# Rotary scores over all 128 rows with zero-padded keys, and a later wait for the cache rows, in a hybrid streaming encoder step

## The chip, the cores and the metric

The kernel runs on one core of one Trainium2 chip. The metric is the device time of one execution in microseconds (us); less is better. Engines are named as in the profile: TensorE (PE, with its weight loads as PEld), VectorE (DVE), ScalarE (ACT), GpSimd (POOL), and SyncE (SP), which only issues DMAs.

## What is computed

The reference is one inference step of a two-layer encoder for 256 prompt frames and 32 sample frames (288 columns in the kernel). Layer 0 mixes tokens with a gated recurrence beside multi-head latent attention; layer 1 with a pooling mixer; both layers then run cross-attention into 256 memory tokens and an MLP. The change touches the latent attention alone. It has 8 heads, each query and key of a head having 128 columns without position and 64 rotary columns; the rotary key is shared by all heads:

```python
def mla_attention(q_nope, q_pe, ckv, kpe, q_pos, w_uk, w_uv):
    q_lat = jnp.einsum('bqhn,chn->bqhc', q_nope, w_uk)
    scale = (QK_NOPE + QK_ROPE) ** -0.5
    k_chunk = jnp.arange(ckv.shape[1]) // CHUNK
    ...
        s = jnp.einsum('bqhc,bkc->bhqk', ql, ckv) + jnp.einsum('bqhr,bkr->bhqk', qp, kpe)
        s = s.astype(F32) * scale
        mask = k_chunk[None, :] <= (qpos // CHUNK)[:, None]
        s = jnp.where(mask[None, None], s, -jnp.inf)
        p = jax.nn.softmax(s, axis=-1).astype(ckv.dtype)
        return jnp.einsum('bhqk,bkc->bqhc', p, ckv)
```

The 256 prompt queries see the 256 prompt keys under a block mask; the 32 sample queries see 128 stored keys and their own 32.

## The kernel before

Each engine has its own program, written out by hand, and the engines meet through semaphores. All the weights stream through four slots of SBUF (RAW): SP loads a chunk when the slot has been used, VectorE splits it into a high and a low part (WH, L1391, and WL, L1393), and TensorE multiplies with three products (L226 to L228). The attention stage has the weights it needs by then; its own order is this.

**Preparation.** VectorE ends the scan of the recurrence (L1484), clears the padding of the latent keys CKT (L1489), splits the chunks of the query weights (phase "uq") and normalises the latent keys (L1494). POOL starts from the end of the scan too: two small copies (L1315, L1316), then the products GT (L1317, L1318), and after ScalarE's copy of it the low part XL (L1320). ScalarE copies the stored cache keys out of PSUM into CKT (L987) and KP (L989), and the queries into QN and QP (L994, L995). QP holds two heads in each of its four tiles: the even head's 64 rotary rows in partitions 0 to 63, the odd head's in 64 to 127. KP holds the one rotary key twice, once in each half. The rotation is done on VectorE for both halves at once (L1505 to L1511); its end is counted in the semaphore "roped". TensorE then makes the keys KN of all heads and the values VV, which ScalarE copies out (L1021, L1027).

**The cache rows.** TensorE transposes the new latent and rotary keys (L606, L607) into PSUM banks 0 to 2, ScalarE copies them to OST (L1031), signals "cacheT_out" and issues four stores. TensorE waits for cacheT_out before it starts the attention, since the value sums write banks 0 and 1.

**The attention units.** There are ten: eight heads of the prompt ("p") and two groups of four heads of the sample ("s"). Three steps of TensorE belong to each, and a chain on VectorE and ScalarE between them:

- scores (mla_scores): for a prompt head two query tiles, each with a product over 128 rows (L621) and one over the 64 rotary rows of the head's half (L622), into one of banks 4 to 6. For a sample group four heads, with the same two products of 32 columns into four 32-row strips of the bank (L629, L630).
- VectorE copies the scores with the mask to SM (L1528, L1530), takes the maximum (L1532, L1533); ScalarE exponentiates (L1044), after loading its table once; VectorE normalises (L1540, L1542).
- turn (mla_turn): TensorE transposes the probabilities into bank 7 (L643); ScalarE copies them to PT (L1054).
- sum (mla_sum): TensorE multiplies values and probabilities (L659, L665, L667) into bank 0 or 1; ScalarE and VectorE take the high and low part (L1063, L1398).

TensorE runs scores two units ahead: scores 0, 1, then for each unit n: scores n + 2, turn n, sum n - 1. VectorE's order is maximum n + 1, normalise n, low part n - 2; the maximum of unit n waits for turn n - 2, which reads the same one of two SM buffers. Every product in fp32 shows in the trace as two weight loads and two matmuls; the text calls them a pair. After the last sum the output projection "wout" begins, whose first chunk is already split, and POOL fetches the memory tokens for cross-attention. There, L704 is the transpose of the memory keys, and L716 a score product of the sample queries (32 columns, 128 rows).

Of the kernel before, what the change touches and what calls it, by code (L numbers as in the profile page):

```python
# [13 lines left out]
D, TP, TS, T = 2048, 256, 32, 288  # L14
P = 128
NK = D // P
DEPTH, NMEM, FF, PAST = 2, 256, 8192, 128
LW, LT = 1024, 8
QL, KVL, ROPE, HEADS = 512, 256, 64, 8
IN_COLS = 2 * LW + QL + KVL + ROPE  # L20
KEYS = TP + PAST + TS
# [20 lines left out]
def build(nc, a, o):  # L42
    f32, f32r = mybir.dt.float32, mybir.dt.float32r
    ALU, ACT, AX = mybir.AluOpType, mybir.ActivationFunctionType, mybir.AxisListType
# [22 lines left out]
    def area(name, shape, off, dt=f32):  # L67
        n = 4
        for s in shape[1:]:
            n *= s  # L70
        assert off % 32 == 0 and off + n <= 72 * KB, name
        return sb(name, shape, at_area + off, dt)
# [10 lines left out]
    RS = sb("RS", [P, T], lay["RS"])  # L83
# [39 lines left out]
    CQH = area("CQH", [P, 4, T], 47616, f32r)  # L123
    CQL = area("CQL", [P, 4, T], 52224, f32r)
    KP = area("KP", [P, KEYS], 56832)
    CPN = area("CPN", [P, KVL + 2 * ROPE], 58496)
    CQ = area("CQ", [P, 4, T], 61056)
    QP = area("QP", [P, HEADS // 2, T], 61056)
    CKV = area("CKV", [P, 2, T], 65664)
    KPE = area("KPE", [P, T], 67968)  # L130
# [28 lines left out]
    ps = nc.alloc_psum_tensor("ps", [P, 8, 512], f32)  # L159
# [24 lines left out]
    def sem(name):  # L184
        which, _, what = name.rpartition("_")
        if which in KIND_OF:
            name = f"{KIND_OF[which]}_{what}"
        if name not in S:
            S[name] = nc.alloc_semaphore(name)
        return S[name]  # L190
# [135 lines left out]
    def _(pe):  # L326
# [218 lines left out]
        for n in range(4):  # L545
            h = (c0 + n) % SLOTS
# [27 lines left out]
        h = c0 % SLOTS  # L574
# [25 lines left out]
            last.then_inc(sem("v_mm") if n < 7 else chunk_used, 1)  # L600

        pe.wait_ge(sem("v_out"), 8)
        pe.wait_ge(sem("roped"), 3)
        for t, (c, rows) in enumerate(((0, 128), (128, 128), (384, 32))):
            for k in range(2):
                nc.tensor.transpose(ps[0:rows, t, k * P:k * P + P], CKT[:, k, c:c + rows], ID)  # L606
# [4 lines left out]
        def mla_scores(n):  # L611
            kind, h = MLA_UNITS[n]
            bank = 4 + n % 3
            if n >= 3:
                pe.wait_ge(sem("mla_sm"), n - 2)
            if kind == "p":
                for t in range(2):
                    q = slice(t * P, (t + 1) * P)
                    po = 64 * (h % 2)
                    out = ps[:, bank, t * 256:(t + 1) * 256]  # L620
                    nc.tensor.matmul(out, QN[:, h, q], KN[:, h, 0:TP], start=True, stop=False)  # L621
                    last = nc.tensor.matmul(out, QP[po:po + 64, h // 2, q], KP[po:po + 64, 0:TP], start=False,  # L622
                                            stop=True)
            else:
                for j in range(4):
                    hh = 4 * h + j
                    po = 64 * (hh % 2)
                    out = ps[32 * j:32 * j + 32, bank, 0:PAST + TS]
                    nc.tensor.matmul(out, QN[:, hh, TP:T], KN[:, hh, TP:KEYS], start=True, stop=False)  # L629
                    last = nc.tensor.matmul(out, QP[po:po + 64, hh // 2, TP:T], KP[po:po + 64, TP:KEYS],  # L630
                                            start=False, stop=True)
            last.then_inc(sem("mla_s"), 1)

        def mla_turn(n):
            kind, h = MLA_UNITS[n]
            pe.wait_ge(sem("mla_p"), n + 1)
            if n >= 1:
                pe.wait_ge(sem("mla_pt"), n)
            sm = SM[n % 2]
            if kind == "p":  # L640
                for t in range(2):
                    for k in range(2):
                        last = nc.tensor.transpose(ps[:, 7, k * 256 + t * P:k * 256 + t * P + P],  # L643
                                                   sm[:, t * 256 + k * P:t * 256 + k * P + P], ID)
            else:
                nc.tensor.transpose(ps[:, 7, 0:P], sm[:, 0:P], ID)
                last = nc.tensor.transpose(ps[0:TS, 7, P:2 * P], sm[:, P:P + TS], ID)
            last.then_inc(sem("mla_t"), 1)
# [19 lines left out]
                                            pt[0:TS, P + 32 * j:P + 32 * j + 32], start=False, stop=True)  # L668
            last.then_inc(sem("mla_o"), 1)

        pe.wait_ge(sem("cacheT_out"), 1)
        NU = len(MLA_UNITS)
        mla_scores(0)
        mla_scores(1)
        for n in range(NU):
            if n + 2 < NU:
                mla_scores(n + 2)
            mla_turn(n)
            if n >= 1:
                mla_sum(n - 1)  # L680
        mla_sum(NU - 1)
# [186 lines left out]
    def _(act):  # L868
# [92 lines left out]
        for m in range(LT):  # L961
# [24 lines left out]
        act.wait_ge(sem("ck_zero"), 1)  # L986
        A(CKT[:, :, TP:TP + PAST], ps[:, 6, 0:2 * P].rearrange("p (k n) -> p k n", k=2), ACT.Copy  # L987
          ).then_inc(sem("pastT_out"), 1)
        A(KP[:, TP:TP + PAST], ps[:, 6, 2 * P:3 * P], ACT.Copy).then_inc(sem("pastT_out"), 1)  # L989

        def queries_out(n):
            act.wait_ge(chunk_used, PHASES["uq"] + n + 1)
# [384 lines left out]
    def _(dve):  # L1377
# [108 lines left out]
                                        col(P_H0 + m), ALU.mult, ALU.add)  # L1486
        last.then_inc(sem("scanned"), 1)
        dve.wait_ge(sem("scanned"), 1)
        V.memset(CKT[:, :, KEYS:512], 0.0).then_inc(sem("ck_zero"), 1)  # L1489
        split(PHASES["uq"], 1, n=4 * 384)  # L1490
        latent_root(2, RELU[:, 0, :])
# [15 lines left out]
        V.tensor_tensor(KPE[:, :], KPE[:, :], COS, ALU.mult)  # L1507
        chain(V.tensor_tensor(QP[:, :, :], QP[:, :, :], bc(COS, 4), ALU.mult))
        V.tensor_tensor(QP[:, :, :], QP[:, :, :], SQM[:, :, :], ALU.add).then_inc(sem("roped"), 1)
        V.tensor_tensor(KP[:, 0:TP], KPE[:, 0:TP], RS[:, 0:TP], ALU.add).then_inc(sem("roped"), 1)  # L1510
        V.tensor_tensor(KP[:, TP + PAST:KEYS], KPE[:, TP:T], RS[:, TP:T], ALU.add).then_inc(sem("roped"), 1)  # L1511
        split(PHASES["uk"], 1)
        split(PHASES["uv"], 1)

# [456 lines left out]
```

## Time and profile before

| | us |
|---|---|
| three runs | 3099.81, 3100.34, 3111.71 |
| median | 3100.34 |
| span of the profiled execution | 3096.8 |
| TensorE busy, matmuls | 2991.3 (97%) |
| VectorE busy | 1919.3 (62%) |
| ScalarE busy | 422.5 (14%) |
| POOL busy | 58.3 (2%) |
| TensorE's share of the chain that ended last | 92% |

The span runs from the first to the last instruction of one profiled execution, whose own device time isn't recorded apart; the median of the runs lies 3.5 us above the span. Times in the rows are us from the start of the span. The profile calls a matmul busy from its start to its modelled end, so a busy TensorE may still have gaps between what it streams; the weight-load rows (PEld) and the chain, which counts from end to end, show them. The granted clock is in parts of full speed: 1.00 is 2.4 GHz and 0.50 is 1.2 GHz.

### The profile page before, as it was taken

Reading aid. Unit: us, or ns where it says so; the run is one execution under the profiler, and the core shown is the slowest. Engines: PE = TensorE matmul, PEld = TensorE weight load, DVE = VectorE, ACT = ScalarE, POOL = GpSimd, SP = SyncE. Lnnn points to the kernel's source line nnn. Section 1 sums busy time; section 2 is a strip of 40 time slices with the busy share of each in tenths; the row PEclk is TensorE's granted clock in tenths of the full one; section 3 lists DMA queues with packets and bytes.
Section 4 is the critical chain, followed back from the end, with each engine's and each line's share of the span. In section 5 each row is a group of like instructions: output and inputs, shape, how many; then the busy total and the mean of one; then the engine's idle time right before and its main releaser. Section 6 shows DMA issues by size and latency. Waiting matters only on the chain.

```text
span 3096.8 us, 46862 instructions
## 1 busy us (share of the span) xinstructions
PE 2991.3 (97%) x20364; PEld 2831.6 (91%) x20364; DVE 1919.3 (62%) x1467; ACT 422.5 (14%) x744; POOL 58.3 (2%) x54
## 2 busy tenths in 40 slices
PE   7999999899999999999999998999999999999998
PEld 6888899689979899999999996898899999999997
DVE  5666666658637766555555568735866555566475
ACT  2000003221120211000110004211121000011001
POOL 0000000100000000000000001000000000000000
PEclk9999999899999999999999998999999999999999
DMA  6666654234444455555555452453455555555452
GB/s 225 216 212 222 213 191 128 96 109 150 150 136 137 135 163 164 166 168 159 167 166 163 150 164 87 150 163 118 141 155 167 167 163 163 163 163 164 149 165 98
DMA packets 432717, 489.46 MB, mean 158 GB/s; under 512 B 16801, under 2 KB 388279, under 8 KB 431223
## 3 DMA queue, kind: packets, MB, share of 16 engines
q1 hardware_dynamic: 421344, 453.01, 47.0%
q0 software_dynamic: 4432, 18.15, 1.7%
q10 hardware_dynamic: 6836, 16.73, 1.5%
q8 instruction: 86, 1.41, 0.2%
q14 instruction: 19, 0.16, 0.0%
HBM read 476.47 MB, written 11.40 MB: 158 GB/s over the span
## 4 chain that ended last, share of the span: by engine, by line
PE 92%; DVE 5%; ACT 1%; DMA 1%; issue 0%; ACTq 0%; DVEq 0%
PE ps L228 25%; PE ps L226 25%; PE ps L227 25%; PE ps L379 4%; PE ps L380 4%; PE ps L381 4%; PE ps L725 1%; PE ps L749 1%; DVE X L1706 1%; DVE WL L1393 1%; DVE X L1700 1%; DVE XL L1398 1%; PE ps L430 0%; PE ps L716 0%; PE ps L622 0%; DMA RAW<-in_xa_wk 0%
## 5 line engine op out<-in xcount | busy, mean ns | idle before, releaser
L226 PE MATMUL ps<-XH,WH 128*128 128x288 f32 x3760 | 1114.7, 296 | 30.0 <-DVE XL L1398 23.1
L228 PE MATMUL ps<-XH,WL 128*128 128x288 f32 x3760 | 1112.7, 296 | 0.0
L227 PE MATMUL ps<-XL,WH 128*128 128x288 f32 x3760 | 1112.7, 296 | 0.0
L1393 DVE TENSOR_TENSOR WL<-RAW,WH 128x2048 fp32r<-128x2048 f32 x433 | 995.3, 2299 | 14.8
L226 PEld LDWEIGHTS ps<-XH,WH 128*128 128x128 f32 x3760 | 708.6, 188 | 40.2 <-DVE XL L1398 20.6
L227 PEld LDWEIGHTS ps<-XL,WH 128*128 128x128 f32 x3760 | 708.8, 189 | 0.6
L228 PEld LDWEIGHTS ps<-XH,WL 128*128 128x128 f32 x3760 | 708.9, 189 | 0.0
L1391 DVE CAST WH<-RAW 128x2048 fp32r<-128x2048 f32 x433 | 528.3, 1220 | 247.0 <-DMA RAW<-in_xa_wk 59.0
L226 PE MATMUL ps<-HH,WH 128*128 128x288 f32 x2048 | 604.7, 295 | 11.1 <-DVE WL L1393 11.1
L227 PE MATMUL ps<-HL,WH 128*128 128x288 f32 x2048 | 606.0, 296 | 0.0
L228 PE MATMUL ps<-HH,WL 128*128 128x288 f32 x2048 | 605.9, 296 | 0.0
L226 PEld LDWEIGHTS ps<-HH,WH 128*128 128x128 f32 x2048 | 385.7, 188 | 12.1 <-issue 12.0
L227 PEld LDWEIGHTS ps<-HL,WH 128*128 128x128 f32 x2048 | 386.2, 189 | 0.1
L228 PEld LDWEIGHTS ps<-HH,WL 128*128 128x128 f32 x2048 | 385.9, 188 | 0.0
L1398 DVE TENSOR_TENSOR HL<-SQH,HH 128x576 f32 (+1 forms) x64 | 48.5, 759 | 311.7 <-ACT HH L1221 311.7
L379 PE MATMUL ps<-WH,MTH 128*128 128x512 f32 x512 | 200.8, 392 | 4.4 <-DVE WL L1393 4.4
L380 PE MATMUL ps<-WL,MTH 128*128 128x512 f32 x512 | 199.8, 390 | 0.0
L381 PE MATMUL ps<-WH,MTL 128*128 128x512 f32 x512 | 199.7, 390 | 0.0
L1217 ACT ACTIVATE RELU<-ps 128x576 f32<-128x576 f32 x64 | 41.8, 653 | 1091.4 <-PE ps L228 1091.4
L379 PEld LDWEIGHTS ps<-WH,MTH 128*128 128x128 f32 x512 | 96.5, 188 | 25.5 <-DVE WL L1393 5.2
L381 PEld LDWEIGHTS ps<-WH,MTL 128*128 128x128 f32 x512 | 96.4, 188 | 20.1
L380 PEld LDWEIGHTS ps<-WL,MTH 128*128 128x128 f32 x512 | 96.5, 188 | 19.6
(284 smaller groups left out, 1450.1 us busy)
## 6 DMA issues: line engine op xcount, KB each, us to landing
RAW<-in_mlp_up SPq DMA_DIRECT2D x128, 1024.0 KB, 5.5
RAW<-in_mlp_down SPq DMA_DIRECT2D x128, 1024.0 KB, 5.4
RAW<-in_xa_wk SPq DMA_DIRECT2D x32, 1024.0 KB, 5.7
RAW<-in_xa_wv SPq DMA_DIRECT2D x32, 1024.0 KB, 5.9
RAW<-in_xa_wq SPq DMA_DIRECT2D x32, 1024.0 KB, 5.4
RAW<-in_xa_wo SPq DMA_DIRECT2D x32, 1024.0 KB, 5.4
RAW<-in_w_in SPq DMA_DIRECT2D x22, 1024.0 KB, 5.2
RAW<-in_w_out SPq DMA_DIRECT2D x16, 1024.0 KB, 5.4
```

The source lines that it names most:

```text
L226: nc.tensor.matmul(out, wh, xh, start=start, stop=False)
L227: nc.tensor.matmul(out, wh, xl, start=False, stop=False)
L228: return nc.tensor.matmul(out, wl, xh, start=False, stop=stop)
L379: nc.tensor.matmul(out, mh, wh, start=start, stop=False)
L380: nc.tensor.matmul(out, mh, wl, start=False, stop=False)
L381: return nc.tensor.matmul(out, ml, wh, start=False, stop=stop)
L725: last = nc.tensor.matmul(ps[:, 4 + h % 2, t * 256:(t + 1) * 256], QX[:, 4 * h + k, t * P:(t + 1) * P], kt[:, k, 0:256], start=k == 0, sto ...
L749: last = nc.tensor.matmul(ps[:, 2 + m // 2, (m % 2) * 256:(m % 2) * 256 + 256], VP[h % 2][:, k, m * P:(m + 1) * P], PX[n % 2][:, k * 256:( ...
L1217: A(RELU[:, :, :], ps[:, 2 * b:2 * b + 2, 0:T], ACT.Relu).then_inc(sem(f"{name}_out{b}"), 1)
L1391: V.tensor_copy(WH[:, s, 0:n], RAW[:, s, 0:n]).then_inc(split_hi, 1)
L1393: V.tensor_tensor(WL[:, s, 0:n], RAW[:, s, 0:n], WH[:, s, 0:n].bitcast(f32), ALU.subtract).then_inc(chunk_split, 1)
L1398: return V.tensor_tensor(out, x, high.bitcast(f32), ALU.subtract)
```

## The change

The keys of the rotary scores become two arrays of 128 rows. KP keeps the rotary key in its first 64 rows and is zero in the others; the new KPO is zero in its first 64 rows and holds the key in the others. A score product takes all 128 rows of the query tile, so both heads of the tile, and the array that is zero for the other head: the sum over 128 rows is the same as that over the head's own 64. VectorE clears the two zero halves after the scan, writes the rotated key in four half operations instead of two whole ones, and ScalarE copies the stored key in two halves. TensorE waits for the zero halves and for the new count of "roped" before it transposes the cache rows. Its wait for cacheT_out moves from before the first scores to the second unit's place in the loop, just before the first value sum. KPO lies where the end of the recurrence's IG was, which is free after the scan.

```diff
     KP = area("KP", [P, KEYS], 56832)
+    KPO = area("KPO", [P, KEYS], 41280)
+    KPZ = (KP, KPO)
+    EVEN, ODD = slice(0, ROPE), slice(ROPE, P)
...
-        pe.wait_ge(sem("roped"), 3)
+        pe.wait_ge(sem("roped"), 5)
+        pe.wait_ge(sem("kp_zero"), 2)
...
-                    po = 64 * (h % 2)
                     out = ps[:, bank, t * 256:(t + 1) * 256]
                     nc.tensor.matmul(out, QN[:, h, q], KN[:, h, 0:TP], start=True, stop=False)
-                    last = nc.tensor.matmul(out, QP[po:po + 64, h // 2, q], KP[po:po + 64, 0:TP], start=False,
-                                            stop=True)
+                    last = nc.tensor.matmul(out, QP[:, h // 2, q], KPZ[h % 2][:, 0:TP], start=False, stop=True)
             else:
                 for j in range(4):
                     hh = 4 * h + j
-                    po = 64 * (hh % 2)
                     out = ps[32 * j:32 * j + 32, bank, 0:PAST + TS]
                     nc.tensor.matmul(out, QN[:, hh, TP:T], KN[:, hh, TP:KEYS], start=True, stop=False)
-                    last = nc.tensor.matmul(out, QP[po:po + 64, hh // 2, TP:T], KP[po:po + 64, TP:KEYS],
-                                            start=False, stop=True)
+                    last = nc.tensor.matmul(out, QP[:, hh // 2, TP:T], KPZ[hh % 2][:, TP:KEYS], start=False,
+                                            stop=True)
...
-        pe.wait_ge(sem("cacheT_out"), 1)
         NU = len(MLA_UNITS)
         mla_scores(0)
         mla_scores(1)
...
             mla_turn(n)
+            if n == 1:
+                pe.wait_ge(sem("cacheT_out"), 1)
             if n >= 1:
                 mla_sum(n - 1)
...
-        A(KP[:, TP:TP + PAST], ps[:, 6, 2 * P:3 * P], ACT.Copy).then_inc(sem("pastT_out"), 1)
+        A(KP[EVEN, TP:TP + PAST], ps[EVEN, 6, 2 * P:3 * P], ACT.Copy)
+        A(KPO[ODD, TP:TP + PAST], ps[ODD, 6, 2 * P:3 * P], ACT.Copy).then_inc(sem("pastT_out"), 1)
...
         dve.wait_ge(sem("scanned"), 1)
+        V.memset(KP[ODD, :], 0.0).then_inc(sem("kp_zero"), 1)
+        V.memset(KPO[EVEN, :], 0.0).then_inc(sem("kp_zero"), 1)
         V.memset(CKT[:, :, KEYS:512], 0.0).then_inc(sem("ck_zero"), 1)
...
-        V.tensor_tensor(KP[:, 0:TP], KPE[:, 0:TP], RS[:, 0:TP], ALU.add).then_inc(sem("roped"), 1)
-        V.tensor_tensor(KP[:, TP + PAST:KEYS], KPE[:, TP:T], RS[:, TP:T], ALU.add).then_inc(sem("roped"), 1)
+        for half, own in zip(KPZ, (EVEN, ODD)):
+            V.tensor_tensor(half[own, 0:TP], KPE[own, 0:TP], RS[own, 0:TP], ALU.add).then_inc(sem("roped"), 1)
+            V.tensor_tensor(half[own, TP + PAST:KEYS], KPE[own, TP:T], RS[own, TP:T], ALU.add
+                            ).then_inc(sem("roped"), 1)
```

## Rows read from the trace of the kernel before

**Rows 1.** Stretches: start:end, length, busy by engine, granted clock, DMA share, GB/s.

```profile
598.00:602.00 4.00, 2.16 (x12) 1.04 (x10) 0.00 (x0) 1.66 (x4) 0.00 (x0) 0.97 0.56 163
602.00:606.00 4.00, 4.00 (x8) 1.83 (x8) 0.00 (x0) 1.28 (x1) 0.00 (x0) 0.50 0.58 191
...
622.00:626.00 4.00, 4.00 (x10) 2.36 (x10) 2.56 (x7) 1.96 (x6) 0.00 (x0) 0.54 0.00 0
```

**Rows 2.** Chain that ended last at the lower clock: start us, us, what.

```profile
617.60 1.15 PE ps L622 x2
...
623.80 0.85 PE ps L621 x2
```

**Rows 3.** Chain that ended last at the full clock: a head, then sample scores.

```profile
635.16 0.87 PE ps L659 x4
636.03 0.43 PE ps L621 x2
636.46 0.63 PE ps L622 x2
...
638.34 0.59 PE ps L643 x4
...
640.57 0.39 PE ps L629 x2
```

**Rows 4.** Timeline at the stage's head: start, us, engine, line, tiles, idle before.

```profile
601.84 1.22 PE L621 MATMUL ps<-KN,QN 128*128 128x256 f32 x2 [1.15 <-ACT OST L1031]
...
603.80 1.28 ACT L1044 ACT_TABLE_LOAD   x1 [2.02 <-issue]
```

**Rows 5.** Timeline of the softmax steps on ScalarE and VectorE.

```profile
608.26 0.51 ACT L1044 ACTIVATE SM<-SM,SMALL 128x256 f32<-128x256 f32 x1 [3.18 <-DVE SMALL L1533]
...
609.17 0.18 ACT L1044 ACTIVATION_READ_ACCUMULATOR SM<-SM,SMALL 128x1 f32 x1
...
631.43 0.69 DVE L1528 TENSOR_TENSOR SM<-ps,CST 128x512 f32<-128x512 f32 x1 [1.10 <-PE ps L643]
...
632.96 0.16 DVE L1540 RECIPROCAL SMALL<-SMALL 128x2 f32<-128x2 f32 x1
...
633.15 0.62 DVE L1542 TENSOR_SCALAR SM<-SM,SMALL 128x256 f32<-128x256 f32 x2
```

**Rows 6.** Chain in the first cross-attention: 32-column products, then transposes.

```profile
881.38 1.89 PE ps L716 x8
...
895.44 0.87 PE ps L704 x8
```

**Rows 7.** Timeline of VectorE and POOL after the scan.

```profile
548.35 0.22 DVE L1489 MEMSET CKT<- 128x192 f32 x1
549.42 1.76 DVE L1393 TENSOR_TENSOR WL<-RAW,WH 128x1536 fp32r<-128x1536 f32 x1
549.52 6.12 POOL L1317 TENSOR_TENSOR GT<-GT,UC 128x2048 f32<-128x2048 f32 x1
...
561.23 5.65 POOL L1320 TENSOR_TENSOR XL<-GT,XH 128x2304 fp32r<-128x2304 f32 x1 [4.69 <-ACT XH L1004]
561.85 6.65 DVE L1393 TENSOR_TENSOR WL<-RAW,WH 128x1536 fp32r<-128x1536 f32 x1
```

**Rows 8.** Timeline: a rotary addition on VectorE, and TensorE's first value product.

```profile
582.28 0.42 DVE L1510 TENSOR_TENSOR KP<-KPE,RS 128x256 f32<-128x256 f32 x1
...
587.17 0.47 PE L597 MATMUL ps<-WH,CKH 128*128 128x512 f32 x1 [0.70 <-ACT KN L1021]
```

**Rows 9.** Projection's first matmul; stretches after it and at cross-attention's head.

```profile
656.86 0.58 PE L226 MATMUL ps<-XH,WH 128*128 128x288 f32 x1 [0.74 <-issue]
...
659.00:660.00 1.00, 1.00 (x7) 1.00 (x7) 1.00 (x1) 0.00 (x0) 1.00 (x2) 0.61 1.07 254
660.00:661.00 1.00, 1.00 (x10) 1.00 (x9) 1.00 (x2) 0.00 (x0) 1.00 (x2) 1.00 0.82 213
...
881.00:882.00 1.00, 0.62 (x3) 0.36 (x4) 0.00 (x0) 0.24 (x1) 1.00 (x2) 1.00 1.09 388
```

## The prediction

> **What bounds the kernel now.** I read the page's busy shares and slices first: TensorE is busy 97% of the span and its clock is at its full level nearly everywhere, so a change pays only where TensorE waits, runs slowly, or has gaps between its matmuls. I then cut the attention stage into stretches of 4 us with the granted clock beside the busy time [rows 1]. The reader should see that TensorE counts as fully busy from 602 to 622 us while its clock stands at 0.50, the lower of its two levels (1.2 instead of 2.4 GHz); it is back only in the stretch that starts at 622. Third, the chain of work that ended last: in this stage it runs through TensorE alone, so what TensorE saves here ends the kernel earlier, as long as VectorE and ScalarE (the softmax) can follow.
>
> The pieces of the chain show what one pair costs (one fp32 product of 256 columns is two weight loads and two matmuls). At the full level a no-position pair (L621) that follows other 128-row work takes 0.43 us, and the value product is 0.87 for four matmuls, 0.43 a pair again; but a rotary pair (L622), which uses 64 rows, takes 0.63, and so do L621 after L622; the four transposes of L643 after L622 take 0.59 [rows 3], against 0.87 for eight transposes after 128-row work in cross-attention [rows 6], that is 0.44 for four. At the lower level the same pair is 0.85 after 128-row work and 1.15 when the rows change [rows 2]. So each change between 128 and 64 rows costs 0.20 us at the full level (0.15 before the transposes) and 0.30 at the lower one. Of one head the two query tiles make four such changes.
>
> The last view is the timeline at the head of the stage: TensorE stands idle for 1.15 us until ScalarE has copied the cache rows into OST, and starts the first scores at 601.84, so it was free at 600.69; ScalarE then issues four stores and loads its exponent table, done at 605.08 [rows 4].
>
> **The change part by part.** *The wait.* The wait for cacheT_out moves behind scores 0 to 3 and turns 0 and 1, to just before the first value sum. Behind it on TensorE stands that sum, which writes banks 0 and 1; the scores and turns in front write banks 4 to 7. ScalarE's copies end by 601.84 [rows 4], and the sum cannot come before 610, so the wait costs nothing in its new place, and no DMA moves with it. The first scores start 1.15 us earlier, at 600.7.
>
> *The scores.* All 32 prompt pairs become 128-row work. I take 0.435 a pair: four pairs 1.74, a turn 0.44, a sum 0.87, so 3.05 us a head for TensorE, against 3.78 now at the full level (0.43 + 3 x 0.63 + 0.59 + 0.87).
>
> *Does the softmax follow?* From the end of one turn VectorE needs 1.53 us (631.43 to 632.96) until it can normalise the head before, then until 633.77, so 2.34 in all [rows 5]; with the next turn's 0.44 and some 0.1 of signalling that is 2.9 a head. TensorE's 3.05 still decides, by a margin of only 0.15.
>
> *The clock.* It fell near 601.8, after TensorE's idle and transposes from 598 on [rows 1], and stayed down for 23 us in which TensorE paid 0.30 us in every 1.15 for a change of rows. With the wait gone and no changes of rows, dense work follows directly on the transposes. The nearest rows on either side: this same head, busy for 2.16 of 4 us, after which the clock was at 0.50 [rows 1]; and the head of cross-attention, where TensorE also runs transposes with waits between them, 0.62 busy in the microsecond shown, and kept 1.00 [rows 9]. With 1.15 us of idle time replaced by matmuls the new head is nearer to the second, so I take it that the clock stays up.
>
> *The timeline that follows.* Scores 0 run 600.7 to 602.45. The first exponent can't start before the table is there, 605.1, and takes 1.1 (608.26 to 609.35 now); VectorE's normalising takes 0.8 [rows 5], so turn 0 is at 607.1. Scores 1 and 2 fit in that time; TensorE is then idle for 1.1. Turn 1 follows by VectorE's path of 2.9, at 610.0 (scores 3 take 1.74 of it). Turn 2 follows by TensorE's 3.05, and so turns 3 to 5: 610.0 + 4 x 3.05 = 622.2. Turn 5 is now at 638.34 [rows 3]. Saved so far: 16.1 us. With the cross-attention price of a matmul (next paragraph) instead of 0.2175, four heads of eight matmuls would save 0.6 less.
>
> *The two sample units.* Over both there are 8 no-position and 8 rotary pairs of 32 x 160, now 0.39 each [rows 3]; every pair changes rows. The nearest 32-column work without a change is cross-attention's, 1.89 us for eight matmuls of 256 columns, 0.236 each [rows 6]; taken by columns that is 0.15 a matmul, 0.30 a pair. The saving is then 16 x 0.09 = 1.4 us. Ends: nothing, if it is the move to another 32-column strip that costs the 0.39; and 1.9, if a pair goes by columns from 0.43 (0.27). I take 1.3, plus 2 x 0.15 for the two turns after these scores.
>
> *What is added ahead.* Two memsets, each 64 rows by 416, stand on VectorE in front of the CKT memset, in a stretch where VectorE's chain (scan, splits of the query weights) sets the end. The only VectorE memset in the trace is 192 wide and takes 0.22 us [rows 7]. Two of 416 cost 0.44 (if the length costs nothing) to 0.95 (if all of it goes by length); a gain is excluded, since they replace nothing. I take the middle, 0.7, all on the path: VectorE has no idle time there to give. The two extra rotary additions cost at most 2 x 0.42 on VectorE [rows 8]; the next splits come that much later, but TensorE waits there for ScalarE's KN copies (0.70 idle, released by KN, same group), so I take nothing. If that cover were gone it would be 0.4. ScalarE's key copy becomes two half copies in a stretch where it next waits for TensorE's first query products; nothing. The waits on roped and kp_zero are over some 15 us before TensorE reaches them.
>
> *Sum.* 16.1 + 1.3 + 0.3 - 0.7 = 17.0 us. The sum is made on a profiled span of 3096.8 us; the median of the runs, 3100.34, lies 3.5 above the span, launch and end, which the change doesn't touch. What follows the stage (output projection, loads, stores) is started by its end and moves with it: SP's loads wait for used weight slots, POOL's for the last value sum. 3100.3 - 17.0 = 3083.3, and I say 3083.4.
>
> **The rivals.** *The clock falls, and dense work brings it back.* The output projection begins at 656.86; the clock averages 0.61 in the microsecond from 659 and 1.00 in the next [rows 9], so dense work had it back in some 3 us. If it falls at 601.8 and returns between 605 and 608, scores 1 end near 606 to 607 and turn 0 comes at 608.5 to 609.3, turns 1 and 2 equally later: 1.4 to 2.1 us lost. 3085.2. For it: the transposes still leave gaps. Against: the cross-attention row.
>
> *POOL goes first.* VectorE's split of 1536 columns takes 1.76 us, but 6.65 when it starts 0.62 after POOL's product of 2304 columns; it ends 1.6 us after that product [rows 7]. So VectorE stood still for it. Today another such split starts at 549.42, just 0.10 before POOL's product GT, which then is the one that waits (6.12 for 2048 columns, where 5.65/2304 a column gives 5.0). The memsets push that split back; if POOL isn't pushed back with it, VectorE waits up to 5.0 us: 0 to 5 on top, 3083.4 to 3088.4, by the middle 3086. Against: POOL's product comes behind its two small copies, which start from the same signal as the memsets and end only with VectorE's conversion. The Trainium skill, SBUF - State Buffer, section "SBUF: two separate sides", has the rule: the two engines share a pair of ports under a lock for the whole instruction, and whichever starts first has it. By that rule the order alone decides, and the trace agrees (4.9 us of the 6.65).
>
> *The clock stays down.* This is the case that ends slower. At the lower level a head is 4 x 0.85 + 0.87 + 1.74 = 6.0 us for TensorE; three scores and the turn put turn 0 at 610.9, turn 1 at 615.2, turn 5 at 639. From there on the change is behind, since the kernel before runs at the full level: the sample units and the tail (638.34 to 656.12, 0.74 before the projection [rows 9], so 17.8 us) would take some 26: 14.2 for the two units by the prices above doubled, and 12 for what is 8.7 at the full level. The end is 9.5 later with the memsets: 3110. It decides only if the clock is still down at turn 5; against it, matmuls of 128 rows without gaps had it back within 3 us [rows 9].
>
> *The change doesn't do what it says.* If the 0.20 belongs to the second product into the same bank and not to the rows, the pairs keep their price and only the wait goes: 3100.3 - 1.15 + 0.7 = 3099.9. Against: the value products also add a second product into their bank, at 0.43 a pair.
>
> **How the numbers follow.** Forecast (clock stays up) 0.52; clock falls and returns 0.33; POOL first 0.08; doesn't do what it says 0.04; clock stays down 0.03. The forecast's own terms allow 3081.5 to 3086 (memsets -0.3 to +0.3, sample pairs -0.6 to +1.3, pair price +0.6, and about a microsecond from the other places where the clock falls). With the second and third cases the range is 3080.5 to 3089.5. About 0.5%, 15.5 us, is what a measurement can tell from no change; the limit is 3084.8. Of the forecast 0.8 lies below it, of the second case 0.35, of the third 0.4: faster 0.56, slower by that much 0.02, same 0.42.
>
> **What would show it.** In the trace after, L621 and the line of the rotary pair both at 0.43 to 0.46 us a pair in the chain, without TensorE's weight-load gaps; the clock at 1.00 from 600 to 640; the exponent's table load still at 603.8 with TensorE idle about 1 us before turn 0; turns some 3.05 us apart; the stage's end near 639 instead of 656; the splits of the query weights later by 0.7. Wrong would be: a clock of 0.50 for more than 6 us, pairs at 0.6, turns 3.3 or more apart (the softmax then decides), or a 5 us split at 550.

## The result, and the profile after

| | kernel before | changed kernel |
|---|---|---|
| median of the executions measured side by side, us | 3101.38 (3094.7 to 3111.71, 6) | 3078.6 (3076.23 to 3087.26, 6) |
| ratio to the kernel before | | 0.9932, interval 0.9916 to 0.9948 |
| the same program measured again (e10, below) | 3101.71 | 3084.05 (3077.34 to 3089.04, 6), ratio 0.9935, interval 0.9919 to 0.9951 |
| span of the profiled execution, us | 3096.8 | 3074.6 |
| first transpose of the cache rows, us | 598.99 | 596.16 |
| turns 0, 5 and 7, us | 615.64, 638.27, 647.38 | 604.28, 619.69, 625.11 |
| first matmul of the output projection, us | 656.86 | 634.57 |

The changed kernel is faster by 0.7%. The two spans differ by 22.2 us, and cutting them at the marks of the table shows where. I count the stage from the first transpose of the cache rows to the end of the last value sum, 0.74 us ahead of the projection: 57.13 us before, 37.67 after, so 19.46 less. Of these 15.75 lie between the stage's start and turn 5, 3.69 between turns 5 and 7, and 0.02 behind turn 7. In these two executions what follows the stage gives nothing back: 22.29 at the projection, 22.2 at the end. The marks in the timelines, three of the kernel before and three of the changed one:

```profile
598.99 0.44 PE L606 MATMUL ps<-CST,CKT 128*128 128x128 f32 x2 [0.69 <-ACT VV L1027]
...
638.27 0.66 PE L643 MATMUL ps<-CST,SM 128*128 128x128 f32 x4
...
647.38 0.66 PE L643 MATMUL ps<-CST,SM 128*128 128x128 f32 x4
```

```profile
596.16 0.44 PE L610 MATMUL ps<-CST,CKT 128*128 128x128 f32 x2 [0.69 <-ACT VV L1030]
...
619.69 0.65 PE L644 MATMUL ps<-CST,SM 128*128 128x128 f32 x4
...
625.11 0.66 PE L644 MATMUL ps<-CST,SM 128*128 128x128 f32 x4
```

The other 2.8 us stand ahead of the stage, and most are not the change's. VectorE's first step on the latent queries is at 536.42 us before and at 533.98 after, 2.44 us apart, and nothing that the diff touches comes earlier. This distance is there from 57 us on, behind the first weights. In the other profiled executions of this case the same step stands 0.85 to 3.63 us behind where it is in this execution of the changed kernel, whatever the program (e10, the same program, has the 3.63). So 0.39 us is left for the preparation from there to the stage, and 19.85 in all for the change. In e10 the preparation is 0.34 longer, which leaves 0.05 and 19.5.

The stretches of the attention stage after (columns as in [rows 1]; the last before the DMA share is the granted clock):

```profile
598.00:602.00 4.00, 4.00 (x20) 3.51 (x20) 2.00 (x4) 1.98 (x4) 0.00 (x0) 1.00 0.90 302
602.00:606.00 4.00, 2.96 (x16) 2.35 (x15) 2.87 (x8) 2.94 (x10) 0.00 (x0) 1.00 0.00 0
...
630.00:634.00 4.00, 3.83 (x24) 3.27 (x23) 0.29 (x1) 0.41 (x2) 0.00 (x0) 1.00 0.00 0
634.00:638.00 4.00, 3.43 (x16) 3.46 (x17) 3.79 (x4) 0.15 (x1) 3.87 (x5) 0.57 0.35 91
```

Where [rows 1] has 0.50 for twenty microseconds, the clock is at its full level until the projection begins. The dip there is the one of [rows 9], which stands in both kernels.

The chain that ended last, one head and then the way into the sample units:

```profile
608.01 0.87 PE ps L660 x4
608.88 0.43 PE ps L624 x2
609.31 0.43 PE ps L625 x2
...
610.61 0.49 PE ps L644 x4
...
619.85 0.50 PE ps L644 x4
620.38 0.70 DVE SM L1535
621.10 0.70 DVE SMALL L1539
...
622.36 0.36 DVE SM L1549
622.76 0.67 PE ps L644 x4
```

Against [rows 3] the rotary pair (now L625) costs what the other pair costs, 0.43. A head is 3.08 us, and behind turn 5 the chain leaves TensorE: scores of the sample no longer stand in it at all, where [rows 3] had 0.39 for each of their pairs. The timeline shows why:

```profile
621.14 0.50 PE L630 MATMUL ps<-KN,QN 128*32 128x160 f32 x8
...
621.43 0.30 PE L631 MATMUL ps<-KP,QP 128*32 128x160 f32 x1
621.45 0.30 PE L631 MATMUL ps<-KPO,QP 128*32 128x160 f32 x1
621.46 0.30 PE L631 MATMUL ps<-KP,QP 128*32 128x160 f32 x1
621.47 0.30 PE L631 MATMUL ps<-KPO,QP 128*32 128x160 f32 x1
...
621.61 0.30 PE L631 MATMUL ps<-KPO,QP 128*32 128x160 f32 x1
...
622.76 0.66 PE L644 MATMUL ps<-CST,SM 128*128 128x128 f32 x4 [0.86 <-DVE SM L1549]
```

Four products for the four 32-column strips start within 0.04 us of each other and overlap. All 16 matmuls of a unit are done in 0.77 us (621.14 to 621.91), where the kernel before took eight pairs of 0.39, or 3.1. Then TensorE waits 0.86 for VectorE's normalising.

Last, VectorE, POOL and TensorE behind the scan, to be laid beside [rows 7]:

```profile
545.95 0.41 DVE L1492 MEMSET KP<- 64x416 f32 x1
...
546.89 0.22 DVE L1494 MEMSET CKT<- 128x192 f32 x1
547.03 4.49 DVE L1394 CAST WH<-RAW 128x1536 fp32r<-128x1536 f32 x1
...
546.15 4.56 POOL L1320 TENSOR_TENSOR GT<-GT,UC 128x2048 f32<-128x2048 f32 x1
...
553.78 0.61 PE L229 MATMUL ps<-CQH,WH 128*128 128x288 f32 x1 [5.15 <-DVE WL L1396]
...
561.54 1.76 DVE L1396 TENSOR_TENSOR WL<-RAW,WH 128x1536 fp32r<-128x1536 f32 x1
...
564.47 7.21 DVE L1396 TENSOR_TENSOR WL<-RAW,WH 128x2048 fp32r<-128x2048 f32 x1
```

POOL's product GT now starts ahead of VectorE's conversion, which takes 4.49 us and ends 0.81 after that product; the same conversion takes 0.95 further on. In return the split of [rows 7] that took 6.65 takes 1.76. The stall behind POOL's XL isn't gone but falls on the split after it, of 2048 columns (7.21, where the kernel before has 2.29); TensorE's idle times show no wait for that one.

The idle time of 5.15 us ahead of 553.78 also takes the clock down. The stretch behind it (columns as in [rows 1]):

```profile
552.00:556.00 4.00, 2.22 (x9) 2.22 (x10) 3.96 (x3) 0.00 (x0) 0.12 (x1) 0.53 0.26 102
```

In the next 4 us it is 0.62, from 560 on 1.00. The kernel before has 0.60 from 560 to 564, behind its idle 2.79.

### The profile page after: what moved, and what is told of

It is laid out like the page before. It is cut to its first block, busy times and chain, and to the rows that moved or that the text cites. A ratio compares the mean times of both kernels' runs of the same rounds, so it can differ in the third digit from the quotient of the medians.

```text
span 3074.6 us, 46868 instructions
## 1 busy us (share of the span) xinstructions
PE 2970.7 (97%) x20364; PEld 2828.5 (92%) x20364; DVE 1922.2 (63%) x1471; ACT 423.6 (14%) x745; POOL 56.0 (2%) x54
## 4 chain that ended last, share of the span: by engine, by line
PE 92%; DVE 4%; ACT 2%; DMA 1%; issue 0%; ACTq 0%; DVEq 0%
PE ps L229 25%; PE ps L231 25%; PE ps L230 25%; PE ps L382 4%; PE ps L384 4%; PE ps L383 4%; PE ps L727 1%; PE ps L751 1%; DVE X L1713 1%; DVE X L1707 1%; DVE XL L1401 1%; PE ps L433 0%; PE ps L718 0%; DVE WL L1396 0%; DMA RAW<-in_xa_wk 0%
```

## Experiments

Stage lengths below are read as above. Preparation is compared after taking off how far the step on the latent queries stands apart.

**The wait alone (e1).** The kernel before with the wait in its new place; the scores stay on 64 rows.

```diff
-        pe.wait_ge(sem("cacheT_out"), 1)
         NU = len(MLA_UNITS)
...
+            if n == 1:
+                pe.wait_ge(sem("cacheT_out"), 1)
```

> The kernel before with the moved wait alone; the rotary pairs keep their 64 rows. Stage means from the first cache-row transpose to the last value sum: 57.1 us in the kernel before, 37.7 in the changed one. Theory A (the idle 1.15 us took the clock down): the clock stays at 1.00, pairs stay at 0.63 and a head at 3.78 us, the stage takes about 44.5 us and the time falls by 12 to 13 us. Theory B (the changes of rows hold the clock down whatever the wait): 0.50 again for some 20 us, the stage 56, the time 1 us lower.

Measured: ratio 0.9954 (0.9939 to 0.9969), stage 45.81 us, 11.3 less than before and 1.3 more than expected; 0.7 of that is a fall of the clock over the stage's last value sums. Its stretch at the first scores (columns as in [rows 1]):

```profile
602.00:606.00 4.00, 4.00 (x14) 1.77 (x12) 1.98 (x4) 2.36 (x5) 0.00 (x0) 1.00 0.53 171
```

And a head in its chain:

```profile
616.34 0.43 PE ps L621 x2
616.78 0.63 PE ps L622 x2
617.40 0.63 PE ps L621 x2
```

The clock stays at 1.00 at the first scores although every change of rows is still there and costs its 0.20. Taking away the idle 1.15 us is enough for it, and the clock is most of what the wait is worth. The mean granted clock of all six executions fits: 0.986 to 0.988, where all 44 of the kernel before on record beside the experiments have 0.979 to 0.985.

**The padding alone (e2).** The changed kernel with the wait back ahead of the first scores.

```diff
+        pe.wait_ge(sem("cacheT_out"), 1)
         NU = len(MLA_UNITS)
...
-            if n == 1:
-                pe.wait_ge(sem("cacheT_out"), 1)
```

> The changed kernel with the wait for cacheT_out back in its old place. Theory A: the clock falls as in the kernel before, the dense 128-row work brings it back within 3 to 6 us, so the stage takes 1.15 + 1.4 to 2.1 us more than in the changed kernel: 40 to 41 us. Theory B: the clock doesn't fall or returns at once: 38.8 us. In both the gain over the kernel before is 16 to 18.5 us.

Measured: ratio 0.9927 (0.9904 to 0.9949), stage 38.59, 0.92 above the changed kernel. Its timeline at the first scores, and then its stretch there:

```profile
602.96 0.70 PE L624 MATMUL ps<-KN,QN 128*128 128x256 f32 x2 [1.15 <-ACT OST L1033]
```

```profile
602.00:606.00 4.00, 3.04 (x14) 2.71 (x15) 0.91 (x2) 1.99 (x4) 0.00 (x0) 1.00 0.90 303
```

The idle 1.15 us is back and the clock doesn't fall, against the expectation that the wait alone took it down. So the fall in the kernel before came with both together: the idle time, and behind it products that change rows at every pair. Each of the two edits removes it alone (all four executions of e2 have a mean clock of 0.986 to 0.988), and the 11.3 us of e1 can't be booked to either: with the padding in place the wait is worth 0.9.

**Fewer changes, no padding (e7).** The kernel before, old wait, with both no-position products of a prompt head first and then both rotary products on 64 rows: two changes of rows a head instead of four.

```diff
+                po = 64 * (h % 2)
                 for t in range(2):
...
-                    po = 64 * (h % 2)
-                    out = ps[:, bank, t * 256:(t + 1) * 256]
-                    nc.tensor.matmul(out, QN[:, h, q], KN[:, h, 0:TP], start=True, stop=False)
+                    q, out = slice(t * P, (t + 1) * P), ps[:, bank, t * 256:(t + 1) * 256]
+                    nc.tensor.matmul(out, QN[:, h, q], KN[:, h, 0:TP], start=True, stop=False, skip_group_check=True)
+                for t in range(2):
+                    q, out = slice(t * P, (t + 1) * P), ps[:, bank, t * 256:(t + 1) * 256]
                     last = nc.tensor.matmul(out, QP[po:po + 64, h // 2, q], KP[po:po + 64, 0:TP], start=False,
-                                            stop=True)
+                                            stop=True, skip_group_check=True)
```

This kernel computes something else: the second tile's first product opens a new sum in the bank while the first tile's is unfinished, and a part of the scores is left out of its first output; which part, no run shows apart. Instructions and sizes are those of the kernel before, so it serves for its times alone.

> The kernel before with, of each prompt head, both no-position products first and then both rotary products (64 rows as before): two changes of rows instead of four. Theory R (0.20 us belongs to each change of rows, 0.30 at the lower clock): a head's chain is 0.43 + 0.43 and 0.43 + 0.63 somewhere in it, 0.40 less a head at the full clock and 0.60 less at the lower, eight heads 3.2 to 4.8 us; the clock still falls, since the wait stays; stage 57.1 - 4 = about 53, 3097. Rival (0.20 belongs to the second product into a bank, or to the pair of 64 rows by itself): every rotary pair stays at 0.63 and the head at 3.8, stage 57.1, time as before.

Measured: ratio 0.9973 (0.9957 to 0.9988), stage 45.50. A head in the chain:

```profile
616.63 0.86 PE ps L620 x4
617.49 1.06 PE ps L623 x4
618.55 0.59 PE ps L644 x4
```

Its stretch at the first scores:

```profile
602.00:606.00 4.00, 4.00 (x16) 2.61 (x16) 1.55 (x3) 1.41 (x2) 0.00 (x0) 1.00 0.63 208
```

Two no-position pairs take 0.86, two rotary pairs 1.06: of the 64-row pairs only the first behind a change costs 0.63, the second 0.43. So the price belongs to the change and not to the 64 rows, and a head is 3.37 instead of 3.78. What I hadn't expected: in the profiled execution the clock stays at 1.00 through 602 to 638, with the old wait. It falls at the stage's end, where the last value sums cost 1.5 us more. The other executions forbid a general reading. Five of the ten have a mean clock of 0.986 to 0.988 and took 3087 to 3093 us, the profiled one among them; five have 0.982 to 0.984, as the kernel before has, and took 3094 to 3100. Where the clock fell in those five no trace shows; that with two changes a head it falls in some executions and not in others fits the numbers best. The ratio above is a mixture of the two.

**Padding the prompt heads alone (e3), and the sample units alone (e4).** The changed kernel with the sample's, or the prompt's, rotary products on the head's own 64 rows.

```diff
e3:
-                    last = nc.tensor.matmul(out, QP[:, hh // 2, TP:T], KPZ[hh % 2][:, TP:KEYS], start=False,
+                    own = (EVEN, ODD)[hh % 2]
+                    last = nc.tensor.matmul(out, QP[own, hh // 2, TP:T], KPZ[hh % 2][own, TP:KEYS], start=False,
...
e4:
-                    last = nc.tensor.matmul(out, QP[:, h // 2, q], KPZ[h % 2][:, 0:TP], start=False, stop=True)
+                    own = (EVEN, ODD)[h % 2]
+                    last = nc.tensor.matmul(out, QP[own, h // 2, q], KPZ[h % 2][own, 0:TP], start=False, stop=True)
```

> The changed kernel with the sample units back on 64 rows (the prompt heads padded). Theory S (with 128 rows alone the four 32-column strips of a sample unit run side by side): a sample unit's scores go back from 0.5 us to 3.1, turn 5 to turn 7 takes some 9 us instead of 5.3, the stage 41.5 us. Rival (the sample units gain only the changes of rows, 0.09 a pair): the stage 39 us.

> The changed kernel with the prompt heads back on 64 rows (the sample units padded, the wait late). Theory A: the clock stays at 1.00, prompt pairs at 0.63, heads 3.78 us apart, sample units as in the changed kernel: stage 44.5 - 3.9 = 40.6 us. Theory B: the clock falls and stays low for some 20 us: stage 52 us.

Measured: e3 0.9924 (0.9902 to 0.9946), stage 41.35; e4 0.9927 (0.9904 to 0.995), stage 41.44. The chain of e3 at the first sample unit:

```profile
622.09 0.39 PE ps L630 x2
622.48 0.39 PE ps L632 x2
```

With the sample on 64 rows the strips stand one after another again, 0.39 a pair, and turns 5 and 7 are 9.1 us apart, as before. This puts 3.7 us on the sample's padding and tells it apart from the prompt's. From e1 to e4 it is 4.4, but in e1 the clock fell a little ahead of the stage's end (0.60 from 642 to 646, the last value sums of the sample at 0.56 instead of 0.33), 0.7 of it. From e4 to the changed kernel, the prompt's padding, it is 3.8. The time ratios are too close together to part these kernels; the stage lengths do it.

**The memsets (e5, e6).** e5 is the kernel before with two memsets into an area that nothing reads; e6 the changed kernel with its memsets behind the fifth split of the query weights.

```diff
e5:
...
+        V.memset(KPO[64:P, :], 0.0)
+        V.memset(KPO[0:64, :], 0.0)
         V.memset(CKT[:, :, KEYS:512], 0.0).then_inc(sem("ck_zero"), 1)
e6:
-        V.memset(KP[ODD, :], 0.0).then_inc(sem("kp_zero"), 1)
-        V.memset(KPO[EVEN, :], 0.0).then_inc(sem("kp_zero"), 1)
...
         split(PHASES["uq"], 4)
+        V.memset(KP[ODD, :], 0.0).then_inc(sem("kp_zero"), 1)
+        V.memset(KPO[EVEN, :], 0.0).then_inc(sem("kp_zero"), 1)
```

> The kernel before plus two VectorE memsets of 64 rows by 416 into an area nothing reads, in the place where the change has its own. Theory P (the memsets alone let POOL go first): POOL's product GT starts near 546.5 us and takes about 4.6 (6.12 in the kernel before), VectorE's conversion behind the memsets takes about 4.5 instead of 0.9, the later split behind XL takes 1.76 instead of 6.65, and the first transpose of the cache rows stands within 0.6 us of the kernel before; time 3100 +- 1.5 against the kernel before of the same chip. Rival (the order is due to the other edits of the change): the split of 1536 columns starts 0.8 later than before and takes 1.76, GT still waits (6.1), the stage starts 0.8 later, +0.8 us.

> The changed kernel with its two memsets moved behind VectorE's split of the fifth query-weight chunk. Theory P: VectorE's split is again first and takes 1.76, GT waits behind it (about 6.1), the conversion takes 0.9, and the later split behind XL takes 6.65 again; the two memsets (0.4 each) stand where they cost 0.4 to 0.8 or nothing; the stage starts 0 to 1.2 us later than in the changed kernel, so 0 to +1.2 us. Rival (the order is not the memsets' doing): GT and the conversion stay as in the changed kernel (4.6 and 4.5) and the time is the same.

Measured: e5 0.9998 (0.9985 to 1.0011), e6 0.994 (0.992 to 0.996). VectorE in e5, then in e6:

```profile
550.40 4.50 DVE L1392 CAST WH<-RAW 128x1536 fp32r<-128x1536 f32 x1
...
564.92 1.76 DVE L1394 TENSOR_TENSOR WL<-RAW,WH 128x1536 fp32r<-128x1536 f32 x1
```

```profile
548.42 0.90 DVE L1394 CAST WH<-RAW 128x1536 fp32r<-128x1536 f32 x1
...
561.79 6.63 DVE L1396 TENSOR_TENSOR WL<-RAW,WH 128x1536 fp32r<-128x1536 f32 x1
```

The memsets alone turn the order round, and moving them turns it back. In the kernel before, POOL's copies start with VectorE's memset and conversion and the first takes 1.12 us; with 0.9 us of memsets in between, both copies (0.19 each) and the start of GT fit in. But the order decides only where VectorE stands still. Net of the start-up, e5's stage begins 0.04 us earlier than that of the kernel before; e6's begins 0.37 later than the changed kernel's, and that of e10, which is the changed kernel, 0.34 later too. The order costs nothing that these runs can tell.

**Neither stall (e8).** e6, and POOL's GT products wait until the fifth split is done, its XL until the first output weights are split; ScalarE's copy XH moves to just ahead of the copies of KN.

```diff
...
+        pool.wait_ge(chunk_split, PHASES["uq"] + 5)
         G.tensor_tensor(GT[:, :, 0:TP], GT[:, :, 0:TP], UC[:, :, 0:TP], ALU.mult)
...
         pool.wait_ge(sem("rec_high"), 1)
+        pool.wait_ge(chunk_split, PHASES["wout"] + 1)
...
```

> The changed kernel with its memsets behind VectorE's split of the fifth query-weight chunk, POOL's GT products held back until that split is done and its XL until the first output-weight split, ScalarE's XH copy moved to just ahead. Theory L (VectorE and POOL lock each other out for whole instructions, and VectorE's splits set when TensorE gets its query weights): no split of 1536 columns takes over 2 us before the stage, TensorE's idle near 548 to 554 goes, the stage starts about 4 to 5 us earlier and the time is 4 to 5 us below the changed kernel's, 3074. Rival (the weights' arrival or ScalarE decides there, so VectorE's stalls are hidden): the stage starts within 1 us of the changed kernel's, time the same; or the late POOL work is then waited for at the output projection, which would show as TensorE idle there and cost up to 10.

Measured: 3075.25 us, ratio 0.991 (0.9891 to 0.9929). All the splits take their short time, and of TensorE's idle 5.15 us there are 0.27 left, with 0.71 at the next split:

```profile
548.35 1.76 DVE L1398 TENSOR_TENSOR WL<-RAW,WH 128x1536 fp32r<-128x1536 f32 x1
...
557.92 1.76 DVE L1398 TENSOR_TENSOR WL<-RAW,WH 128x1536 fp32r<-128x1536 f32 x1
...
550.17 0.40 PE L229 MATMUL ps<-CQH,WH 128*128 128x288 f32 x1 [0.27 <-DVE WL L1398]
```

```profile
552.00:556.00 4.00, 3.29 (x26) 3.06 (x24) 3.96 (x7) 1.80 (x3) 0.00 (x0) 1.00 0.59 238
```

The stage starts at 591.18, and net of the start-up that is 6.4 us earlier than in the changed kernel, where 4 to 5 was expected; its length is 0.2 more, 37.87. Of the 6.4 the idle time is 4.2 (5.15 less 0.27 and 0.71). Some 2.1 are the clock: from the start behind the idle time to the first matmul of L571 the changed kernel takes 18.24 us and e8 16.16 without its idle 0.71, and the clock at the head of this stretch is 1.00 (the last row above) instead of 0.53. So the stalls were on the path, and cost more than their length. The three edits of e8 were not tried apart. Not all of it arrives at the end: between the stage and 662 us 1.1 is lost, 1.7 in cross-attention between 893 and 925, and 0.8 further on. The span ends 1.2 us earlier, or 2.6 if the start-up is taken off.

**The exponent's table earlier, and the changed kernel again (e11, e10).** e11 is e8 with a one-column exponent on ScalarE ahead of the wait for the cache rows' transposes; e10 is the changed kernel with no edit, beside it.

```diff
+        A(SMALL[:, 379:380], ONES[:, 0:1], ACT.Exp)
         act.wait_ge(sem("cacheT"), 1)
```

> The kernel with POOL's products held back (the one of e8), with the exponent's table loaded by one small exponent on ScalarE before the copies of the cache rows, where ScalarE waits 1.78 us for TensorE's transposes. Theory T (turn 0 waits for the first exponent, and that for the table): the table load of 1.28 us goes from after the stores to before the copies, turn 0 comes 1.2 us earlier after the stage's start (6.9 instead of 8.1), the turns behind it stay 3.08 apart, stage 36.6 instead of 37.9; and as against the changed kernel the stage starts 6 us earlier: 6 to 8 us below it, 3071 to 3073. Rival 1 (VectorE's normalising, not the table, holds turn 0): stage unchanged, 37.9. Rival 2 (the earlier stage is given back behind it, at the clock's dips in the output projection or in cross-attention): 2 to 4 us below the changed kernel only.

> The changed kernel once more, beside the next kernel on one chip. Theory: its stage has the length of the changed kernel (37.7 us, clock 1.00) and POOL again goes first (GT about 4.6, conversion 4.5); the time stands 22 +- 2 us below the kernel before. Rival (part of the 22 us of the first comparison belongs to the start-up of that one execution): 20 or less.

Measured: e11 3076.48 us, ratio 0.9917 (0.9903 to 0.993); e10 0.9935 as above. In e11 the table load stands at 590.86, ahead of the copies, and the first exponent can start as soon as the maximum is there:

```profile
596.28 0.51 ACT L1048 ACTIVATE SM<-SM,SMALL 128x256 f32<-128x256 f32 x1 [2.58 <-DVE SMALL L1543]
...
597.01 0.69 DVE L1542 TENSOR_REDUCE SMALL<-SM 128x2 f32<-128x512 f32 x1
...
597.80 0.16 DVE L1550 RECIPROCAL SMALL<-SMALL 128x2 f32<-128x2 f32 x1
```

The exponents of head 0 end at 597.4, but VectorE is at the maximum of head 1, which stands ahead of the normalising of head 0 in its program. Turn 0 comes 7.77 us after the stage's start instead of 8.10: 0.33 gained, not 1.2. Both intervals hold the other's ratio, so e11 is not shown to be better than e8. That either is better than the changed kernel in time isn't shown by separate intervals either (0.9903 to 0.993 against 0.9919 to 0.9951, beside each other on one chip); what is shown is the earlier stage.

e10 shows how far one program moves. Its median is 17.7 us below the kernel before beside it, where 22 with a margin of 2 was expected. Its profiled execution took 3089.04 us, 11.5 more than that of the first profile. Its start-up is 3.6 longer, its preparation 0.3. The value sums of the sample ran partly at the lower clock:

```profile
634.00:638.00 4.00, 4.00 (x18) 3.54 (x18) 0.29 (x1) 0.28 (x1) 0.00 (x0) 0.64 0.00 0
638.00:642.00 4.00, 3.26 (x13) 3.03 (x14) 2.10 (x3) 0.28 (x1) 2.17 (x2) 0.50 0.00 0
```

That is 1.7 us on the stage (39.39). Another 1.0 is in the projection, 1.7 in cross-attention at the same place as in e8, and some 2.8 behind that. So in this execution 5.5 us of the gain are gone again behind the stage. The twelve executions of the changed kernel lie at 3076 to 3081 (seven) and 3087 to 3089 (five). The losses of 1.0 to 1.7 us behind the stage also stand in e5 and e6, so they are no price of holding POOL back.

## Why the prediction was right and wrong

The forecast was 3083.4 us with a range from 3080.5 to 3089.5. The first comparison gave 3078.6, below the range; the second 3084.05, in it. Which of the two came out is chance: of the twelve executions of the changed kernel six lie below 3080.5 and six above. The steps can be judged more sharply than the time, since the marks in the traces part the 19.85 us of the change from the start-up; 3100.34 less 19.85 is 3080.5, the very end of the range, where the forecast took 17.0. Of the 2.85 us between them 2.1 are the sample units and 1.1 the memsets; the stage up to turn 5 gave 0.35 less than forecast.

**The step that failed: the two sample units.** The sum had 1.3 for their pairs and 0.3 for two turns, with 0 and 1.9 as ends of the first, so 1.6. Measured between turns 5 and 7: 3.69. I priced the pairs one after another, by the nearest row with 32 columns [rows 6], and both ends kept that picture. What changes is not the price of a pair but whether the four strips may run beside each other: 16 matmuls in 0.77 us instead of 3.1, and e3 shows that it hangs on the rows alone. TensorE's scores fell by 4.7 us in the two units, of which 1.0 went to waiting for VectorE (0.86 and 0.12 us from the last score product to the two turns). From the start of a turn to the start of its sum it is 0.49 us before and after, so the 0.3 for the turns had nothing behind it in that measure. The softmax decides there, which I had asked of the prompt's heads only. The Trainium skill has the rule that I left out, in "TensorEngine Tiling (Array Packing)", section "Key Properties": tiles work independently and load and multiply in parallel, but changing the tiling mode, as against only the tile, drains the engine. The traces of e3 and of the changed kernel agree with both halves of it (0.39 a pair with changes, 0.77 for the whole unit without). For the prompt's pairs e1 has the price of such a change, 0.20 us at the full clock.

**The wait and the clock: right in the result, incomplete in the cause.** The clock stayed up, as forecast with 0.52 against 0.33 for a short fall. I named idle time and changes of rows together, and never asked what either would do alone. e1 and e2 answer it: no idle time, or no changes in the prompt's heads, kept it up, in the profiled execution and by the mean clock in all the others. Half of the changes (e7) kept it up in the profiled execution, and by the mean clock in about half of them. Why the clock needs both to fall stays open.

**The prompt's pairs: right.** 0.435 was taken, 0.43 measured; the turn 0.44 taken, 0.49 measured, so 3.08 a head for 3.05. The rival that the change does not do what it says is out by that, and e7 excludes its mechanism (a second product into the same bank) directly: its second rotary pair is a second product too, at 0.43.

**Turn 0 and the softmax: right in the number, partly for another reason.** Turn 0 was put 8.1 us behind the stage's start and stood at 8.12, and turn 1 at 11.20 where I had 11.0. I let the table decide turn 0. It and VectorE's second maximum decide within 0.3 us of each other, as e11 shows. Start to turn 5 saved 15.75 for a forecast of 16.1. TensorE's period decided from turn 2 on, as the thin margin of 0.15 allowed.

**The memsets and POOL: the unlikely rival came, at another price.** Two memsets cost 0.94 us with their gaps (545.95 to 546.89), against 0.44 to 0.95 and a middle of 0.7. But POOL went first, a case that I gave 0.08, against the argument that its small copies would end only with the conversion. They did end only then in the kernel before; the memsets don't hold them up. I then priced it at 0 to 5 us on top, having ruled out a gain, and missed that the second stall of [rows 7], 6.65 us, would move to a split that TensorE doesn't wait for: TensorE's idle 5.15 at 553.78 replaced idle times that add up to 4.9 in the same stretch (2.79 at 559.86 and 2.11 at 568.55). So the term of -0.7 came out as +0.4 in the first profile and +0.05 in e10; one program moves by as much as it gains. For this pair of engines the Trainium skill's rule in "SBUF — State Buffer", section "SBUF: two separate sides", has the order decide who waits; the traces of e5 and e6 agree.

**Nothing given back behind the stage: right in the first pair of profiles** (22.29 us at the projection, 22.2 at the end), not in every execution: e10 lost 5.5 there.

## What to carry to other kernels

When rows are padded so that neighbouring products agree in their rows, look for products in separate column strips first: there the gain is the overlap of the strips, not the price of a change. And ask of a stretch at the low clock what each of its causes does alone; here either of two edits removed the same fall of the clock, worth some 11 us, so their separate gains don't add. A stall between two engines that only changes its place is still there to be gained, and with it what the clock loses behind the idle time (6.4 us here for 4.2 of idle time). And look at the mean clock of every execution before reading a rule out of the one that was profiled.

## What the runs showed of the hardware

- A change between 128 and 64 rows costs 0.20 us at the full clock, whichever way round (e1); the second of two 64-row pairs costs 0.43 like any other (e7).
- Four strips of 32 columns side by side: 16 matmuls over 160 columns took 0.77 us with 128 rows throughout, and 3.1 us where 128 and 64 rows alternate (e3).
- The clock fell to 0.50 behind 1.15 us of idle time with four changes of rows a head, and stayed at 1.00 with the same idle time and no changes (e2), or with four changes and no idle time (e1). With two changes and the idle time it stayed up in the profiled execution, and by the mean clock in five of ten (e7).
- Behind 5.15 us of idle time the clock was at 0.53 and 0.62 in the next two stretches of 4 us (changed kernel), and at 1.00 there where 0.27 us was left of it (e8).
- VectorE's memsets of 64 by 416 take 0.41 us each and let POOL's copies run at 0.19 us; behind its memset of 128 by 192, with a conversion next, the first copy took 1.12.
- A conversion on VectorE that comes behind POOL's product takes 4.49 us instead of 0.95, all of it shown as busy time. The busy share of VectorE does not tell such a stall from work.
